# Sample attention: products of four row groups in turn, memory keys loaded earlier

### Which function is being tuned?

```python
# two mixers: 256 past tokens and the 4 new ones, 4 heads of 64
s = einsum('bqhd,bkhd->bhqk', q, k) * HEAD_DIM**-0.5   # + a bias of forget gates or distances, masked
o = einsum('bhqk,bkhd->bqhd', softmax(s), v)
# cross attention: 256 memory tokens, 4 heads of 256
q = (xn @ wq).reshape(..., 4, 256)
s = einsum('bqhd,bkhd->bhqk', q, cache_mem_k) * 256**-0.5
o = einsum('bhqk,bkhd->bqhd', softmax(s), cache_mem_v)
```

### What was edited?

In four loops the order of the products is turned: the sequences of four different row groups come innermost, and the chunks outside of them. In the score loops the even sequences (0, 2, 4, 6) come first and then the odd ones, since a pair shares its rows; in the value loops sequences 0 to 3 and then 4 to 7. The scores of the new tokens stand behind those of the past in each group of four. The products are the same. The waits for the memory keys and values are gathered, four in front of each half. The signal that a sequence's key products are through comes with its last chunk. On SP the memory keys are loaded in the order 0, 2, 4, 6, 1, 3, 5, 7 and between weight blocks 23 and 24 instead of behind block 27; the memory values follow in the same order.

```diff
--- before.py
+++ after.py
@@ -579,12 +579,15 @@
             sp.dma_start(gr[:, r, :], io["gains"][r:r + 1, :].to_broadcast([P, D])).then_inc(S.sem("gr_in"), 16)
         sp.dma_start(MK[:], io["o_memk"].rearrange("(c p) m -> p c m", p=P)).then_inc(S.sem("mk_in"), 16)
         sp.dma_start(MV[:], io["o_memv"].rearrange("(k p) n -> p k n", p=P)).then_inc(S.sem("mv_in"), 16)
-        for b in range(23, 28):
+        load_block(23)
+        K_ORDER = (0, 2, 4, 6, 1, 3, 5, 7)
+        for b in K_ORDER:
+            sp.dma_start(MR[:, b, :], io["mk_s"][b]).then_inc(S.sem(f"mr{b}_in"), 16)
+        for b in range(24, 28):
             load_block(b)
-        for i in range(2 * B):
-            if i >= B:
-                sp.wait_ge(*at("pe_mr", ("k", i - B)))
-            sp.dma_start(MR[:, i % B, :], io["mk_s" if i < B else "mv_s"][i % B]).then_inc(S.sem(f"mr{i % B}_in"), 16)
+        for b in K_ORDER:
+            sp.wait_ge(*at("pe_mr", ("k", b)))
+            sp.dma_start(MR[:, b, :], io["mv_s"][b]).then_inc(S.sem(f"mr{b}_in"), 16)
         for b in range(28, 31):
             load_block(b)
         sp.wait_ge(*at("dve_cx", "ys"))
@@ -991,14 +994,18 @@
                        skip_group_check=True)
                 else:
                     pe.wait_ge(S.sem("dk_in"), 16)
-                for b in range(B):
-                    rows = slice(32 * (b // 2), 32 * (b // 2) + 32)
-                    for c in range(2):
-                        k = KTB[:, b, :, c, :] if g == 0 else KTD[:, b, c, :]
-                        mm(ps[rows, 0:PAST], QB[:, g, b, c, :], k, start=g == 1 and b % 2 == 0 and c == 0,
-                           stop=False, skip_group_check=True)
-                        ins = mm(ps[rows, PAST:PAST + TS], QB[:, g, b, c, :], hT[:, kc + c, T:N], start=False,
-                                 stop=True, skip_group_check=True)
+
+                for odd, c in ((0, 0), (0, 1), (1, 0), (1, 1)):
+                    for new in range(2):
+                        for b in range(odd, B, 2):
+                            rows = slice(32 * (b // 2), 32 * (b // 2) + 32)
+                            if new:
+                                ins = mm(ps[rows, PAST:PAST + TS], QB[:, g, b, c, :], hT[:, kc + c, T:N], start=False,
+                                         stop=True, skip_group_check=True)
+                            else:
+                                k = KTB[:, b, :, c, :] if g == 0 else KTD[:, b, c, :]
+                                mm(ps[rows, 0:PAST], QB[:, g, b, c, :], k, start=g == 1 and odd == 0 and c == 0,
+                                   stop=False, skip_group_check=True)
                 ins.then_inc(*inc("pe_sa", ("sc", g)))
             for g in range(2):
                 pe.wait_ge(*at("dve_sa", ("p", g)))
@@ -1011,13 +1018,16 @@
                 pe.wait_ge(S.sem("gv_in" if g == 0 else "dv_in"), 16 * 16 if g == 0 else 16)
                 pe.wait_ge(*at("act_gn", ("rms", 2 * g)))
                 v = VB if g == 0 else VD
-                for b in range(B):
-                    pair, rows = slice(b // 2 * 32, b // 2 * 32 + 32), slice(32 * (b % 4), 32 * (b % 4) + 32)
-                    o = PS[rows, 6 + g, b // 4 * GW:(b // 4 + 1) * GW]
-                    for kt in range(2):
-                        mm(o, PTs[:, g, kt, pair], v[:, b, kt, :], start=kt == 0, stop=False, skip_group_check=True)
-                    ins = mm(o, PTs[0:TS, g, 2, pair], hTok[0:TS, 2, vc:vc + GW], start=False, stop=True,
-                             skip_group_check=True)
+                for first in (0, 4):
+                    for kt in range(3):
+                        for b in range(first, first + 4):
+                            pair, rows = slice(b // 2 * 32, b // 2 * 32 + 32), slice(32 * (b % 4), 32 * (b % 4) + 32)
+                            o = PS[rows, 6 + g, b // 4 * GW:(b // 4 + 1) * GW]
+                            if kt < 2:
+                                mm(o, PTs[:, g, kt, pair], v[:, b, kt, :], start=kt == 0, stop=False, skip_group_check=True)
+                            else:
+                                ins = mm(o, PTs[0:TS, g, 2, pair], hTok[0:TS, 2, vc:vc + GW], start=False, stop=True,
+                                         skip_group_check=True)
                 ins.then_inc(*inc("pe_sa", ("o", g)))
             for g in range(2):
                 pe.wait_ge(*at("act_sa", ("o", g)))
@@ -1092,13 +1102,16 @@
 
             pe.wait_ge(*at("pool_cx", "q"))
             pe.wait_ge(*at("act_lin", ("unit", LAST[27])))
-            for b in range(B):
-                rows = slice(32 * (b // 2), 32 * (b // 2) + 32)
-                pe.wait_ge(S.sem(f"mr{b}_in"), 16)
+            for odd in range(2):
+                for b in range(odd, B, 2):
+                    pe.wait_ge(S.sem(f"mr{b}_in"), 16)
                 for c in range(KC):
-                    ins = mm(PS[rows, 0, 0:MEM], QX[:, b, c, :], MR[:, b, c * MEM:(c + 1) * MEM],
-                             start=b % 2 == 0 and c == 0, stop=b % 2 == 1 and c == KC - 1, skip_group_check=True)
-                ins.then_inc(*inc("pe_mr", ("k", b)))
+                    for b in range(odd, B, 2):
+                        rows = slice(32 * (b // 2), 32 * (b // 2) + 32)
+                        ins = mm(PS[rows, 0, 0:MEM], QX[:, b, c, :], MR[:, b, c * MEM:(c + 1) * MEM],
+                                 start=odd == 0 and c == 0, stop=odd == 1 and c == KC - 1, skip_group_check=True)
+                        if c == KC - 1:
+                            ins.then_inc(*inc("pe_mr", ("k", b)))
 
         def scross_v():
 
@@ -1108,15 +1121,17 @@
                 ins = tr(PS[:, 1, kt * P:(kt + 1) * P], SSx[:, kt * P:(kt + 1) * P], ident)
             ins.then_inc(*inc("pe_cx", "pts"))
             pe.wait_ge(*at("act_cx", "pts"))
-            for b in range(B):
-                pair, rows = slice(b // 2 * 32, b // 2 * 32 + 32), slice(32 * (b % 4), 32 * (b % 4) + 32)
-                pe.wait_ge(S.sem(f"mr{b}_in"), 16 * 2)
+            for first in (0, 4):
+                for b in range(first, first + 4):
+                    pe.wait_ge(S.sem(f"mr{b}_in"), 16 * 2)
                 for half in range(2):
                     for kt in range(2):
-                        a = kt * D + half * 512
-                        ins = mm(PS[rows, 2 + 2 * (b // 4) + half, :], PTy[:, kt, pair], MR[:, b, a:a + 512],
-                                 start=kt == 0, stop=kt == 1, skip_group_check=True)
-                ins.then_inc(*inc("pe_mr", ("v", b)))
+                        for b in range(first, first + 4):
+                            pair, rows = slice(b // 2 * 32, b // 2 * 32 + 32), slice(32 * (b % 4), 32 * (b % 4) + 32)
+                            a = kt * D + half * 512
+                            ins = mm(PS[rows, 2 + 2 * (b // 4) + half, :], PTy[:, kt, pair], MR[:, b, a:a + 512],
+                                     start=kt == 0, stop=kt == 1, skip_group_check=True)
+                ins.then_inc(*inc("pe_mr", ("v", first + 3)))
             pe.wait_ge(*at("dve_cx", ("o", len(CUNITS) - 1)))
             for j in range(2):
                 pe.wait_ge(*at("act_cx", ("ox", j)))
```

### What did one profiled run look like?

How to read it: one execution, slowest core, us unless ns; L and a number is a source line. 1 busy time by engine, 2 the same in 40 slices (tenths; PEclk the granted TensorE clock), 3 DMA queues, 4 the chain that set the end, 5 groups by cost and what they waited for, 6 DMA issues and landing times.

```text
span 1422.8 us, 17786 instructions
## 1 busy us (share of the span) xinstructions
PE 1284.7 (90%) x7186; PEld 917.8 (65%) x7186; DVE 703.5 (49%) x1676; ACT 269.6 (19%) x620; POOL 342.7 (24%) x350
## 2 busy tenths in 40 slices
PE   6999999887988999899999999997778889988987
PEld 5777868663266765699899999996664333333322
DVE  2442213452022021229989999208998445555452
ACT  2232111331011110221111100116762000000001
POOL 0500030710000000013443343102335333334330
PEclk9999996897578999899999999996557999999999
DMA  8420122821053692835899999975667999999994
GB/s 288 124 79 30 60 86 89 297 69 59 0 179 99 269 322 96 285 102 200 324 412 402 409 417 408 369 244 172 187 191 261 415 415 414 415 415 414 415 416 174
DMA packets 119266, 356.39 MB, mean 250 GB/s; under 512 B 10064, under 2 KB 55056, under 8 KB 108432
## 3 DMA queue, kind: packets, MB, share of 16 engines
q1 hardware_dynamic: 77968, 214.69, 40.2%
q0 software_dynamic: 38912, 138.46, 26.2%
q10 hardware_dynamic: 2304, 2.10, 0.4%
HBM read 347.70 MB, written 5.42 MB: 248 GB/s over the span
## 4 chain that ended last, share of the span: by engine, by line
PE 74%; DMA 16%; DVE 4%; issue 3%; ACT 2%; SPq 1%; ACTq 0%; POOL 0%; DVEq 0%
PE ps L1189 20%; DMA DR<-peer_v 15%; PE ps L677 9%; PE ps L685 8%; PE ps L1216 6%; PE ps L1230 5%; PE ps L1141 5%; PE ps L1236 2%; PE ps L1018 2%; PE ps L1099 2%; PE ps L785 1%; PE ps L1117 1%; PE ps L1019 1%; PE ps L998 1%; PE ps L1048 1%
## 5 line engine op out<-in xcount | busy, mean ns | idle before, releaser
L1189 PEld LDWEIGHTS ps<-xT,DR 128*128 128x128 f32 x2048 | 278.2, 190 | 0.8 <-issue 0.8
L1189 PE MATMUL ps<-xT,DR 128*128 128x160 f32 x2048 | 278.5, 299 | 0.0
L1230 PE MATMUL ps<-DR,S 128*128 128x512 f32 x512 | 240.0, 614 | 33.3 <-DMA DR<-peer_v 32.4
L1230 PEld LDWEIGHTS ps<-DR,S 128*128 128x128 f32 x512 | 94.2, 193 | 179.1 <-issue 99.5
L2229 POOL DMA_INDIRECT GRa<-peer_u,eidx x65 | 69.7, 1073 | 313.3 <-DVE act L2067 148.8
L1216 PE MATMUL ps<-Aoh,Boh 128*128 128x128 f32 x320 | 81.6, 438 | 32.2 <-issue 28.1
L677 PE MATMUL ps<-xT,W 128*128 128x288 f32 x416 | 107.1, 416 | 1.3 <-DVE xT L1601 0.9
L1216 PEld LDWEIGHTS ps<-Aoh,Boh 128*128 128x128 f32 x320 | 71.2, 328 | 42.4 <-issue 42.4
L2229 POOL DMA_INDIRECT GRb<-peer_u,eidx x63 | 70.3, 1116 | 104.1 <-DVE act L2067 56.3
L677 PEld LDWEIGHTS ps<-xT,W 128*128 128x128 f32 x416 | 79.6, 194 | 23.6 <-DVE xT L1601 1.0
L2229 POOL DMA_INDIRECT GRb<-peer_v,eidx x64 | 66.0, 1031 | 107.7 <-DVE gr L2078 42.8
(11 more groups left out here) (441 smaller groups left out, 1601.6 us busy)
## 6 DMA issues: line engine op xcount, KB each, us to landing
DR<-peer_uT SPq DMA_DIRECT2D x64, 1024.0 KB, 8.0
DR<-peer_v SPq DMA_DIRECT2D x64, 1024.0 KB, 13.6
W<-w_in SPq DMA_DIRECT2D x11, 1024.0 KB, 5.4
MR<-mk_s SPq DMA_DIRECT2D x8, 1024.0 KB, 13.8
MR<-mv_s SPq DMA_DIRECT2D x8, 1024.0 KB, 4.8
PW<-peer_wq SPq DMA_DIRECT2D x8, 1024.0 KB, 10.0
W<-ca_wk SPq DMA_DIRECT2D x4, 1024.0 KB, 5.6
W<-ca_wv SPq DMA_DIRECT2D x4, 1024.0 KB, 5.8
```

The lines of the kernel that those rows point to most:

```text
L1189: ins = mm(PS[:, bank, third * DT:(third + 1) * DT], DR[:, b % NDR, k * P:(k + 1) * P], xTd[:, k, :], start=k == 0, stop=k == KC - 1)
L1230: halves(lambda half, cs: mm(PS[:, 2 + half, :], SM[:, b, 32:DT], DR[:, i % NDR, cs], start=False, stop=b == NE - 1, skip_group_check=True))
```

### How fast was the old version?

| | us |
|---|---|
| median of 3 runs | 1422.92 (1422.29 to 1425.94) |
| profiled execution | 1424.6 |
| its span, first to last instruction | 1422.8 |
| PE busy | 1284.7 (90%) |
| DVE, ACT, POOL busy | 703.5, 269.6, 342.7 |
| mean granted clock of PE | 0.906 of full |

### What was predicted before the run?

PE, 74% of the chain, was taken to work one row group at a time in the changed loops. Savings 7.1 + 39.3 + 1.0 + 18.2 + 8.8 = 74.4 us gave 1350.2 profiled, 1348.5 as median, range 1342 to 1362.

### Faster or slower?

Run time went down by 4.8%.

The changed kernel takes 1351.44 us (median of 4 runs, 1347.7 to 1352.83), the kernel before 1422.61 (4 runs, 1406.91 to 1425.94): a ratio of 0.9516, 95% interval 0.9443 to 0.9589. The forecast was 1348.5, range 1342 to 1362. The profiled execution took 1352.83, its span 1351.0. Lines in the changed file lie 3 to 15 higher: L1007 and L1003 are the scores, L1027 and L1029 the values, L1111 the memory keys, L1132 the memory values.

The account below looks back on a forecast made before the run.

Parts of the forecast that it names:

- The price of a rotation: In the turned loops, four passes on four row groups take the time of one: 0.215 us at 256 columns, full clock.
- Scores: Sample attention's score loops: over at 339.5 instead of 346.58 us, 7.1 us saved.
- the narrow passes: The 64 score passes of 32 columns: taken at 0.12 us a rotation, 1.92 us in all; 0.03 if all four go together.
- Values: Sample attention's products with the values: 45.10 us fall to 5.8 at full clock, 39.3 saved; half clock gives 33.7.
- Full clock: The turned values loop runs at full clock and not at 0.50 as before; chance 0.56.
- the change of width: Values loop: surcharge for each change between 128-row and 32-row weights, 0.145 us at half clock, 0.07 at full.
- the reason given for it: Values at full clock because PE's 1.72 us idle stays, but scores before and values after now keep all four row groups busy.
- Norms: Transposes and norms behind the values: L1033's 3.96 us halve at full clock; 1.0 us saved, between 0 and 2.0.
- Loads: Earlier memory key loads and memory value loads released in two bursts: cost 0, no wait for W or MR over 1 us.
- half clock: Rival: the values stage stays at clock 0.50, savings 33.7 and 0 for values and norms, 1355 us; chance 0.28.
- late transfers: Rival: memory keys' gain returns as a wait for memory values, up to 18.2 us, and 3 for block 24; 1353 to 1370; chance 0.10.
- serial rotation: Rival: in the turned loops PE finishes a pass before the next row group may start; 1434 or 1493 us; chance 0.04.

### Why was the prediction right?

**The price of a rotation** came from L681 in the same trace and held: 7.24 us in the chain for the memory keys and 7.12 for the memory values, forecast 7.1 each. The rule of the Trainium skill that spoke against it ("TensorE: Matmul & The Clock Gate", Part 3, "The mechanism") did not limit these loops: the values stage has 97 loads, some 10.7 us at about 0.11 each, and lasts 6.26 us with a matmul under way all the time; PEld is busy for 2.28 of them. The same section says that matmuls start strictly in the order of the program. By that the natural order of the keys takes 20.9 us; it took 7.36, so here passes of a free row group start ahead of earlier ones of a busy group.

**Scores**: forecast 7.1, saved 7.9. The mis-sized term is the narrow passes, for which I took 0.12 a rotation at full clock; the chain shows 0.06 for two rotations, the lower bound. By itself that would have saved 8.6. The clock took the rest back: it rose 5.6 us after the first score (0.60 over 7.05 us) and not after 4.3.

**Values**: forecast 5.8, took 6.26. Full clock, the likelier case, came true. The mis-sized term is the change of width, which I halved with the clock: 24 x 0.215 + 8 x 0.14 = 6.3. By the same prices the old loop at full clock would take 96 x 0.215 + 32 x 0.14 = 25.1, so of the 38.8 saved some 20 belong to the clock and 19 to the overlap; that split is worked out, since no trace has the old loop at full clock.

That the turned loop had full clock was right, but the reason given for it is not shown. The pause ahead of the transposes, 1.72 us before, is 1.76 in the changed kernel. In the three traces with the old loop the clock was still at 1.00 when the loop began, fell 0.2 to 0.8 us later and stayed at 0.50 for 51 us. In the eleven traces with a turned loop, on four row groups or two, it did not fall there, so none of them shows what the loop would do with a clock that has fallen. One row group at a time is not enough to bring the clock down: the memory keys before ran so at 1.00 for 25.25 us.

The old loop may not always lose the clock either. In the 13 executions of the kernel before, a mean clock of 0.918 over 1405 us stands for some 230 us at half clock and one of 0.906 over 1424 us for some 268 (estimates from these means). The 38 between them are worth 19 us, all of the distance between the two groups. The kernel with only the memory loops turned keeps the old loop and has the same two (1395 to 1396 us at 0.905 to 0.908, once 1378.53 at 0.917); the kernels with a turned loop that ran four times have not. So the old loop probably kept full clock where the mean was 0.917 or more, and against those executions the change saves some 56 us and not 71. None of them was traced, so this is not shown.

**Norms**: forecast 1.0 between bounds of 0 and 2.0, saved 2.2. Not only L1033's 3.96 us shrank, to 2.21, but the transposes ahead of it as well, from 1.06 to 0.60. This gain hangs on the clock and is not assured: in the kernel with the memory values in runs of four the clock fell behind the values, and the same line took 3.90.

**Loads**: no wait of PE on W or MR, as forecast. SP needed 6.1 us for the eight issues instead of 4.2, still ahead of block 24's:

```profile
377.19 6.12 SPq L585 DMA_DIRECT2D MR<-mk_s  x8
386.53 37.85 SPq L523 DMA_DIRECT2D W<-ca_wq  x4
451.83 5.27 SPq L590 DMA_DIRECT2D MR<-mv_s  x8
```

Block 24 had landed at 408.8, 5.6 us ahead of its first product. The memory values' loads are issued by 457.1, but the last landed only at 475.1, 26.9 us after the start of the keys where the forecast had 25. That is behind the first use at 473.73 and 2.1 us ahead of the second half at 477.19, which alone needs it, so the wait of nothing came out with little room.

**The median** missed by 2.9 us, less than the 5.1 by which the unchanged first stretch happened to run longer in the profile. The steps add up to 76.5, with 0.7 and -0.1 for stretches that the forecast left at nothing, against 74.4 forecast; terms that were too small and too large partly made up for each other, and so far the closeness of the sum is luck.

The rivals: half clock is out (1.00 in the turned values loop of every trace), late transfers are out (no wait, and no difference without the early loads), serial rotation is out (7.24 us for the keys, where one serial step a pass gives 27.5).

### What carries over to other kernels?

Four products that write 32 rows each, on four row groups, took the time of one here. Where such products stand one after the other, look for a loop of that shape elsewhere in the trace that already changes its row group, and take the price from there. The chunks of one sequence should not follow each other for more than four passes (two float32 products); it is not needed to change at every product. Keep products with another height of weights together, for each change cost about 0.14 us here. Read the granted clock beside a loop whose passes take twice their time, and the clock of several executions before a gain is put down to a loop.

### What did the runs show that was not expected?

Each row group holds about four passes at a time, the one at work among them: 128 passes on four row groups took 7.2, 7.4, 15.3 and 22.0 us with runs of 2, 4, 8 and 16 passes on the same rows, and 25.3 with 32. A change between 128-row and 32-row weights costs about 0.14 us at full clock and at half clock, so it does not scale with the clock. The clock of the old values loop is worth some 20 us by the prices above, more than a quarter of what the whole change brought, and by the times and mean clocks it seems to differ between executions of the same kernel.
